# Four memory weight tiles of the mLSTM step as split products instead of full-width products

## The chip, the cores and the metric

The kernel runs on one core of a Trainium2 chip. The metric is the device time of one launch in microseconds (us), the median of several runs. Every time below comes from the runs or from one profiled execution of the kernel before the change.

## What is computed

Two blocks of two layers each, on 256 rows of width 1024, in float32. The change lies in the first layer of the first block. That layer runs a mixer (an SSD half and an mLSTM half side by side, with one output projection `ev_w_out`), then cross-attention to a memory of 256 rows, then a layer of selected experts. For the attention of each layer the memory is normalised and multiplied by `xa_wkv` of that layer, which gives keys and values:

```python
def mem_cross_attention(hn, mem_n, wq, wkv, wo):
    q = (hn @ wq).reshape(bsz, seq, XATTN_HEADS, XATTN_HEAD_DIM)
    k, v = jnp.split(mem_n @ wkv, 2, axis=-1)
    ...
for layer in range(DEPTH):
    hn = rms_norm(h, norm_mix[layer])
    mix = even_mixer(hn, ...) if layer % 2 == 0 else odd_mixer(hn, ...)
    h = h + mix.astype(h.dtype)
    mem_n = rms_norm(mem, norm_mem[layer])
    h = h + mem_cross_attention(rms_norm(h, norm_xattn[layer]), mem_n, xa_wq[layer], xa_wkv[layer], xa_wo[layer])
    h = h + peer_ffn(rms_norm(h, norm_ffn[layer]), ...)
```

The product `mem_n @ xa_wkv` does not depend on the rows `x`, so it can be done at any time before its attention. The part that the change touches is that of layer 1 (kept under the name "01"), done during the mLSTM step of layer 0.

## The kernel before

**Weights.** All weights come in tiles of 1024 x 256 (1 MB, laid out as 128 partitions x 8 chunks x 256 columns) in one fixed order, the list `plan` made by `weight_order`. `feed`, on SyncE's queue, loads them into a ring of four slots (`RING`); the load of tile n waits until tile n - 4 is marked free in `tile_freed`.

**Two ways to multiply.** Most tiles are split: VectorE casts the tile to a rounded format (the high part, in one of two slots, `HIGH`) and writes the difference back into the ring (the low part); TensorE then makes three products for each chunk of 128 rows, high x high, high x low and low x high, each of a 128 x 128 stationary and a 128 x 256 moving operand. The activations are split in the same way; `hT` is the pair of high columns (the memory of `normed_columns`) and low columns (that of `normed`). `split_next` (L437 to 457) splits the next tile in plan order: it waits for the load, and for the tile two splits before it to be free, because there are two slots. Tiles in the set `whole` are left out of that order; they are multiplied as they are, in full float32, one product for each chunk, which stands in the trace as two records.

**Memory tiles** are whole tiles. `begin_memory` (L518) lists for each tile two "sides" (a side is one output of 128 x 256 from eight chunks: a block of keys, for tiles 0 to 3 of `xa_wkv`, or a block of values, for tiles 4 to 7). A side is two units of four chunks. `multiply_side` (L604) makes units, on two banks kept for sides; ScalarE copies each side out (`keep_side`, L625), and SyncE stores it to memory (`store_side`, L592), and feeds the ring behind the store.

**The stretch around the change.** Before the mLSTM step, `columns_out` (L1050) and `rows_out` (L1130) project the normalised rows by four tiles of `ev_w_in` each; VectorE evacuates, splits tiles ahead, and in `rows_out` runs the short convolution in between (`convolve_rest`, L2076). Each column tile of `rows_out` ends with this line, and the block ends when all engines are through:

```python
                    self.split_next(dve, self.taken + 1)
```

Then comes the mLSTM step (`mlstm`, L2018; its block from L2105), written out by hand for each engine. TensorE: 24 head projections; memory tile 0; turns and scores; memory tile 1 and the first side of tile 2; further turns; 20 sums of states and outputs with the other sides between them; both sides of the values' tile 4 around `turn_out(0)` and `turn_out(1)`, which turn the two gated blocks of 128 rows to columns. `turn_out(b)` waits for the four gatings of `gate_out(b)` on VectorE. VectorE has the exponents' sums first, then `wv` (the weighted values, L2373), the two weighted score blocks (L2379), `divide(0)`, then this loop, and behind it `mean(0)`, the corrections of the second block (L2389), `divide(1)`, `gate_out(0)` and the rest:

```python
            while k.splits <= k.taken + 1:
                k.split_next(dve, k.taken + 2)
```

In the kernel before, that loop splits the first two tiles of `ev_w_out`. The output projection itself (`land`, products at L928 to L930) follows the mLSTM step without a new norm. The memory's columns for "01" lie in `gain_row`, fetched from device memory during `rows_out` (`fetch_memory`, L2052).

## Time and profile before

| | |
|---|---|
| median of 3 runs | 3288.23 us (3284.37 to 3289.87) |
| the profiled execution | 3285.75 us; its span 3283.9 us |
| TensorE busy | 2854.2 us, 87% of the span, 17520 matrix products |
| VectorE busy | 2441.1 us, 74% |
| ScalarE busy | 771.0 us, 23% |
| GpSimd busy | 618.8 us, 19% |
| moved by DMA | 868.24 MB, mean 264 GB/s |
| mLSTM step | from 213.84 to 289.02 us |
| split, whole tile | cast 1188 ns and subtraction 2212 ns, means over 243 tiles and quarters |

The shares are means over stages with different limits. A row of a timeline gives start, duration, engine, source line, operation, output <- inputs and a count; "[2.84 <-DVE ...]" says how long the engine was idle before it and what ended that. Matmul records overlap (a product of 256 columns is listed with 0.28 us, but the next one starts 0.11 to 0.12 us later), so rates are read from starts. A window row gives, for a stretch, its length, the busy time of TensorE, its weight loads, VectorE, ScalarE and GpSimd, then the granted clock of TensorE as a share of full speed, the DMA share and GB/s.

### The profile page before, as it was taken

Reading aid. Unit: us, or ns where it says so; the run is one execution under the profiler, and the core shown is the slowest. Engines: PE = TensorE matmul, PEld = TensorE weight load, DVE = VectorE, ACT = ScalarE, POOL = GpSimd, SP = SyncE. Lnnn points to the kernel's source line nnn. Section 1 sums busy time; section 2 is a strip of 40 time slices with the busy share of each in tenths; the row PEclk is TensorE's granted clock in tenths of the full one; section 3 lists DMA queues with packets and bytes.
Section 4 is the critical chain, followed back from the end, with each engine's and each line's share of the span. In section 5 each row is a group of like instructions: output and inputs, shape, how many; then the busy total and the mean of one; then the engine's idle time right before and its main releaser. Section 6 shows DMA issues by size and latency. Waiting matters only on the chain. (4 is left out here: it accounts for less than half of the span.)

```text
span 3283.9 us, 44518 instructions
## 1 busy us (share of the span) xinstructions
PE 2854.2 (87%) x17520; PEld 2248.3 (68%) x17520; DVE 2441.1 (74%) x4651; ACT 771.0 (23%) x1993; POOL 618.8 (19%) x520
## 2 busy tenths in 40 slices
PE   8999987777777889877777777999998999998899
PEld 8889853333333789533333325999887999997898
DVE  7455687777776886877777767878747878877786
ACT  4322222222222343222222222011323001023300
POOL 0000034444444100344444441000000000000000
PEclk9999998888998999988888888999999999999899
DMA  6454699999999637899999996665204666652464
GB/s 211 147 172 155 212 377 419 416 410 419 408 402 421 230 104 237 341 419 417 419 415 399 407 421 253 195 202 162 68 28 154 192 204 185 207 184 87 135 195 148
DMA packets 471089, 868.24 MB, mean 264 GB/s; under 512 B 18912, under 2 KB 399712, under 8 KB 403168
## 3 DMA queue, kind: packets, MB, share of 16 engines
q0 software_dynamic: 73728, 536.90, 39.6%
q1 hardware_dynamic: 396864, 328.24, 31.6%
q8 instruction: 139, 2.28, 0.3%
q14 instruction: 70, 0.57, 0.0%
q10 hardware_dynamic: 288, 0.24, 0.0%
HBM read 855.89 MB, written 9.44 MB: 264 GB/s over the span
## 5 line engine op out<-in xcount | busy, mean ns | idle before, releaser
L2834 PE MATMUL banks<-arena,arena 128*128 128x512 f32 x1744 | 911.6, 681 | 315.7 <-ACT arena L2911 315.7
L2834 PEld LDWEIGHTS banks<-arena,arena 128*128 128x128 f32 x1744 | 370.4, 219 | 838.5 <-issue 448.9
L2792 POOL DMA_INDIRECT arena<-in_peer_uv,arena x512 | 613.8, 1199 | 1310.9 <-PE banks L2834 636.5
L3069 DVE CUSTOM_DVE_ANT_0 arena<-arena,normed 128x1024 f32<-128x1024 f32 x512 | 625.8, 1223 | 226.8 <-DMA arena<-in_peer_uv,arena 224.2
L457 DVE TENSOR_TENSOR weight_ring_part<-weight_ring,weight_high_parts 128x2048 fp32r<-128x2048 f32 (+3 forms) x243 | 537.6, 2212 | 8.3
L3623 PE MATMUL banks<-normed_columns_part,weight_high_parts 128*128 128x256 f32 x1408 | 394.1, 280 | 2.9 <-DVE weight_ring_part L457 2.4
L3624 PE MATMUL banks<-normed_part,weight_high_parts 128*128 128x256 f32 x1408 | 391.8, 278 | 0.0
L3625 PE MATMUL banks<-normed_columns_part,weight_ring_part 128*128 128x256 f32 x1408 | 391.6, 278 | 0.0
L454 DVE CAST weight_high_parts<-weight_ring 128x2048 fp32r<-128x2048 f32 (+3 forms) x243 | 288.6, 1188 | 92.6 <-PE banks L930 64.9
L928 PE MATMUL banks<-weight_high_parts,arena_part 128*128 128x256 f32 x1200 | 337.3, 281 | 7.0 <-PEq L397 3.9
L929 PE MATMUL banks<-weight_ring_part,arena_part 128*128 128x256 f32 x1200 | 334.1, 278 | 0.0
L930 PE MATMUL banks<-weight_high_parts,arena_part 128*128 128x256 f32 x1200 | 334.1, 278 | 0.0
L3623 PEld LDWEIGHTS banks<-normed_columns_part,weight_high_parts 128*128 128x128 f32 x1408 | 267.2, 190 | 4.7 <-DVE weight_ring_part L457 3.2
L3624 PEld LDWEIGHTS banks<-normed_part,weight_high_parts 128*128 128x128 f32 x1408 | 266.5, 189 | 0.1
L3625 PEld LDWEIGHTS banks<-normed_columns_part,weight_ring_part 128*128 128x128 f32 x1408 | 266.2, 189 | 0.0
L1104 PE MATMUL banks<-normed_columns_part,weight_high_parts 128*128 128x256 f32 x816 | 237.6, 291 | 5.0 <-PEq L397 2.5
L928 PEld LDWEIGHTS banks<-weight_high_parts,arena_part 128*128 128x128 f32 x1200 | 226.3, 189 | 8.7 <-issue 4.5
L1105 PE MATMUL banks<-normed_part,weight_high_parts 128*128 128x256 f32 x816 | 231.5, 284 | 0.0
L1106 PE MATMUL banks<-normed_columns_part,weight_ring_part 128*128 128x256 f32 x816 | 231.4, 284 | 0.0
L930 PEld LDWEIGHTS banks<-weight_high_parts,arena_part 128*128 128x128 f32 x1200 | 227.4, 190 | 0.0
L929 PEld LDWEIGHTS banks<-weight_ring_part,arena_part 128*128 128x128 f32 x1200 | 226.1, 188 | 0.2
L2911 ACT ACTIVATE arena<-constants,arena 128x128 f32<-128x128 f32 x436 | 141.7, 391 | 242.9 <-DVE arena L3080 238.6
(606 smaller groups left out, 4265.9 us busy)
## 6 DMA issues: line engine op xcount, KB each, us to landing
weight_ring<-in_ffn_w_gate SPq DMA_DIRECT2D x88, 512.0 KB, 3.7
weight_ring<-in_ffn_w_up SPq DMA_DIRECT2D x88, 512.0 KB, 4.9
weight_ring<-in_ev_w_in SPq DMA_DIRECT2D x33, 1024.0 KB, 5.5
weight_ring<-in_ffn_w_down SPq DMA_DIRECT2D x32, 1024.0 KB, 5.2
weight_ring<-in_od_w_in SPq DMA_DIRECT2D x23, 1024.0 KB, 5.3
weight_ring<-in_peer_wq SPq DMA_DIRECT2D x16, 1024.0 KB, 5.6
weight_ring<-in_xa_wkv SPq DMA_DIRECT2D x13, 1024.0 KB, 5.7
weight_ring<-in_ev_w_out SPq DMA_DIRECT2D x12, 1024.0 KB, 5.4
```

The lines of the kernel that those rows point to most:

```text
L454: dve.tensor_copy(high, w).then_inc(self.split.sem, 1)
L457: dve.tensor_tensor(low, w, high.bitcast(F32), ALU.subtract).then_inc(self.split.sem, 1)
L928: pe.matmul(bank(j, b), high[:, k, x], w_high[:, c, :], start=k == 0, stop=False)
L929: pe.matmul(bank(j, b), high[:, k, x], w_low[:, c, :], start=False, stop=False)
L930: mm = pe.matmul(bank(j, b), low[:, k, x], w_high[:, c, :], start=False, stop=k == kc - 1)
L1104: pe.matmul(bank, w_high[:, c, w], high[:, c, :], start=c == 0, stop=False)
L2792: pool.indirect_dma_start(out=ring[:, slot(i, s), :], out_offset=None, in_=table, in_offset=bass.IndirectOffsetOnAxis(ap=index[:, i % 2, s ...
L2834: mm = pe.matmul(k.ps[:, 2 * b + half, :], diag[:, g % 2, s, :], v, start=n == b * PEER_TOPK, stop=n == last_mixed[b])
L3069: dve.tensor_tensor_reduce(out=ring[:, here, 0:D], in0=ring[:, here, 0:D], in1=k.xn[:, i % NB, :], scale=1.0, scalar=0.0, op0=ALU.mult, op ...
L3623: pe.matmul(bank, w_high[:, c, w], high[:, c, :], start=c == 0, stop=False)
L3624: pe.matmul(bank, w_high[:, c, w], low[:, c, :], start=False, stop=False)
L3625: mm = pe.matmul(bank, w_low[:, c, w], high[:, c, :], start=False, stop=c == KC - 1)
```

## The change

Memory tiles 0 to 3 of layer 1 (all four tiles of keys) leave the set `whole` and join the split order; tile 4 stays whole. `begin_memory` gets the pair `parts`, here `hT`, and `multiply_side` makes three products for each chunk of a tile that is not whole. VectorE writes the memory's high and low parts into `hT` (`normed_columns` and `normed`, which nothing else reads between the projection before and the turns of the output projection), and signals this with two semaphores that another stage owns. TensorE's first side waits for the low part instead of the fetch. Four calls `split_memory(t)` are put between VectorE's operations; each splits tile t if that has not happened yet.

```diff
@@ -314,6 +314,8 @@
         self.sd_normed = self.rw_reader
         self.sd_columns = self.rw_owned
         self.sd_high = self.rw_own
+        self.ml_memory_high = self.sd_rows
+        self.ml_memory_low = self.sd_kept
         self.ft_low = self.rw_turned
         self.ft_key = self.rw_rows
         self.ft_squares = self.rw_grammed
@@ -515,7 +517,7 @@
             pe.wait_ge(self.split.sem, 2 * at + 2)
         return self.tile(self.high, at % HIGH, n), self.tile(self.ring_low, n % RING, n)
 
-    def begin_memory(self, name, memT, tiles=None, first=None):
+    def begin_memory(self, name, memT, tiles=None, first=None, parts=None):
 
         keys, vals = self.kept[name]
         if first is None:
@@ -523,12 +525,12 @@
         half = keys.shape[1] * P // WIDTH
         for at, t in enumerate(range(2 * half) if tiles is None else tiles):
             n = first + at
-            assert n in self.whole
+            rows = memT if n in self.whole else parts
             for j in range(2):
                 if t < half:
-                    self.side.append((n, j, True, memT, keys[:, 2 * t + j, :]))
+                    self.side.append((n, j, True, rows, keys[:, 2 * t + j, :]))
                 else:
-                    self.side.append((n, j, False, memT, vals[:, j, (t - half) * WIDTH:(t - half + 1) * WIDTH]))
+                    self.side.append((n, j, False, rows, vals[:, j, (t - half) * WIDTH:(t - half + 1) * WIDTH]))
             self.tile_freed[n] = (self.side_done, len(self.side))
 
     def begin_late(self, name, memT, tiles, places):
@@ -610,14 +612,23 @@
 
                     pe.wait_ge(self.side_out.sem, s - SIDE_BANKS + 1)
 
-                if n is not None:
+                if n in self.whole:
 
                     pe.wait_ge(self.loaded[n % RING].sem, self.loads(n))
-            w = self.side_place[s] if n is None else self.tile(self.ring, n % RING, n)
             bank, cut = self.ps[:, bank_at + s % SIDE_BANKS, 0:WIDTH], slice(j * P, (j + 1) * P)
-            for c in range(u % 2 * HALF, u % 2 * HALF + HALF):
-                a, b = (w[:, c, cut], xT[:, c, :]) if is_key else (xT[:, c, cut], w[:, c, :])
-                mm = pe.matmul(bank, a, b, start=c == 0, stop=c == KC - 1)
+            chunks = range(u % 2 * HALF, u % 2 * HALF + HALF)
+            if n is not None and n not in self.whole:
+                w_high, w_low = self.weights(pe, n)
+                x_high, x_low = xT
+                for c in chunks:
+                    for w, x, ends in ((w_high, x_high, False), (w_high, x_low, False), (w_low, x_high, c == KC - 1)):
+                        a, b = (w[:, c, cut], x[:, c, :]) if is_key else (x[:, c, cut], w[:, c, :])
+                        mm = pe.matmul(bank, a, b, start=c == 0 and w is w_high and x is x_high, stop=ends)
+            else:
+                w = self.side_place[s] if n is None else self.tile(self.ring, n % RING, n)
+                for c in chunks:
+                    a, b = (w[:, c, cut], xT[:, c, :]) if is_key else (xT[:, c, cut], w[:, c, :])
+                    mm = pe.matmul(bank, a, b, start=c == 0, stop=c == KC - 1)
             if u % 2:
                 mm.then_inc(self.side_done.sem, 1)
                 self.side_done.adds(1)
@@ -1435,7 +1446,9 @@
     add_whole(tiles_of(ins["xa_wkv"][0], 0, 2 * D))
     add(tiles_of(w, 2576, 3600))
     add_streamed(tiles_of(w, 3600, 4624))
-    add_whole(tiles_of(ins["xa_wkv"][1], 0, 2 * D)[0:8 - LATE])
+    memory = tiles_of(ins["xa_wkv"][1], 0, 2 * D)
+    add(memory[0:4])
+    add_whole(memory[4:8 - LATE])
     add_streamed(tiles_of(ins["ev_w_out"][0], 0, D))
     attention(0)
     w = ins["od_w_in"][0]
@@ -2081,7 +2094,7 @@
     k.rows_out(k.hT, [WIDTH] * 4, lambda e, j, b, bank: e.activation(og[:, b, j * WIDTH:(j + 1) * WIDTH], bank, ACT.Sigmoid,
                                                                      scale=k.rs[:, b:b + 1]),
                also=fetch_memory, vector_then=convolve_rest)
-    k.begin_memory("01", memT, range(8 - LATE))
+    k.begin_memory("01", memT, range(8 - LATE), parts=k.hT)
     u0, s0 = k.side_units, k.side_units // 2
     assert k.side_units % 2 == 0
     k.side_units = 2 * len(k.side)
@@ -2168,7 +2181,7 @@
             for n in range(8, 24):
                 project(n)
 
-            pe.wait_ge(k.fetched.sem, k.fetched.total)
+            pe.wait_ge(k.ml_memory_low.sem, k.ml_memory_low.start + 1)
             k.multiply_side(pe, u0, u0 + 4)
 
             pe.wait_ge(k.ml_kept.sem, k.ml_kept.start + 24)
@@ -2340,6 +2353,11 @@
                     t = slice(b * P, (b + 1) * P)
                     dve.scalar_tensor_tensor(low[:, 8 + m, t], column_bank(b, m // 4)[:, m % 4, :], k.col("ml_norm", m),
                                              high[:, 8 + m, t].bitcast(F32), ALU.mult, ALU.subtract).then_inc(k.columns_split.sem, 1)
+
+            def split_memory(t):
+                n = k.side[s0 + 2 * t][0]
+                if k.splits <= n:
+                    k.split_next(dve, n + 1)
             step(dve.tensor_tensor(key_log, gates[:, :, 16:20], bcum, ALU.subtract))
             step(dve.memset(v_ext[:, :, :, DIM:DIM + 1], 1.0))
             settled()
@@ -2367,16 +2385,26 @@
             step(dve.tensor_tensor(decay_prev, decay_prev, peak, ALU.subtract))
             dve.tensor_tensor(bias, bcum, peak, ALU.subtract).then_inc(k.ml_biased.sem, 1)
 
+            dve.wait_ge(k.fetched.sem, k.fetched.total)
+            dve.tensor_copy(k.hT[0], memT).then_inc(k.ml_memory_high.sem, 1)
+
+            dve.wait_ge(k.ml_memory_high.sem, k.ml_memory_high.start + 1)
+            dve.tensor_tensor(k.hT[1], memT, k.hT[0].bitcast(F32), ALU.subtract).then_inc(k.ml_memory_low.sem, 1)
+            split_memory(0)
+            split_memory(1)
+
             dve.wait_ge(k.ml_raised.sem, k.ml_raised.start + 9)
 
             dve.wait_ge(k.ml_kept.sem, k.ml_kept.start + 24)
             dve.tensor_tensor(wv, v_ext[:, 0], bc(w_end, DIM + 1), ALU.mult).then_inc(k.ml_values.sem, 1)
+            split_memory(2)
             for b in range(NB):
 
                 dve.wait_ge(k.ml_scored.sem, k.ml_scored.start + b + 1)
 
                 dve.wait_ge(k.ml_raised.sem, k.ml_raised.start + 9 + H * (b + 1))
                 dve.tensor_tensor(shares[:, b], score_bank(b), shares[:, b], ALU.mult).then_inc(k.ml_weighted.sem, 1)
+            split_memory(3)
             divide(0)
             while k.splits <= k.taken + 1:
                 k.split_next(dve, k.taken + 2)
@@ -2395,7 +2423,7 @@
             gate_out(1)
             keep_rest(0)
             keep_rest(1)
-        for signal, count in ((k.ml_projected, 24), (k.ml_kept, 24), (k.ml_diag, NB), (k.ml_spread, NB), (k.ml_biased, 2),
+        for signal, count in ((k.ml_memory_high, 1), (k.ml_memory_low, 1), (k.ml_projected, 24), (k.ml_kept, 24), (k.ml_diag, NB), (k.ml_spread, NB), (k.ml_biased, 2),
                               (k.ml_raised, 19), (k.ml_turned, 4), (k.ml_rows, 4), (k.ml_scored, NB), (k.ml_weighted, NB),
                               (k.ml_values, 1), (k.ml_summed, 20), (k.ml_sums, 16), (k.ml_inverse, NB), (k.ml_squares, NB * H),
                               (k.ml_mean, NB), (k.ml_root, NB), (k.ml_gated, NB * H), (k.ml_columns, NB), (k.ml_high, NB * 8),
```

On VectorE, at the end of `rows_out`, the kernel before runs as follows (`weight_high_parts` and `weight_ring_part` are the two outputs of a split; L2064 and L2066 are the convolution; the number behind `weights_loaded` is the ring slot):

```order
L454 CAST weight_high_parts<-weight_ring 128x2048 [waits products_ready,weights_loaded2,vector_done]
L457 TENSOR_TENSOR weight_ring_part_49<-weight_ring,weight_high_parts 128x2048 [waits weight_parts_split]
L2064 TENSOR_SCALAR arena_1674<-arena_1670,feature_columns 128x256
L2066 SCALAR_TENSOR_TENSOR arena_1674<-arena_1670,feature_columns,arena_1674 128x256 [waits vector_done] x3
L2064 TENSOR_SCALAR arena_1674<-arena_1670,feature_columns 128x256 [waits vector_done]
...
L397 UNCONDITIONAL_BRANCH [waits vector_done]
L2296 UNCONDITIONAL_BRANCH [waits barrier_Pool_Activation_PE_DVE_SP_release]
```

and the changed kernel:

```order
L456 CAST weight_high_parts<-weight_ring 128x2048 [waits products_ready,weights_loaded2,vector_done]
L459 TENSOR_TENSOR weight_ring_part_49<-weight_ring,weight_high_parts 128x2048 [waits weight_parts_split]
L2077 TENSOR_SCALAR arena_1674<-arena_1670,feature_columns 128x256
L2079 SCALAR_TENSOR_TENSOR arena_1674<-arena_1670,feature_columns,arena_1674 128x256 [waits vector_done] x3
L456 CAST weight_high_parts<-weight_ring 128x2048 [waits products_ready,weights_loaded3,vector_done]
L459 TENSOR_TENSOR weight_ring_part_49<-weight_ring,weight_high_parts 128x2048 [waits weight_parts_split]
L2077 TENSOR_SCALAR arena_1674<-arena_1670,feature_columns 128x256
...
L399 UNCONDITIONAL_BRANCH [waits vector_done]
L2309 UNCONDITIONAL_BRANCH [waits barrier_Pool_Activation_PE_DVE_SP_release]
```

One more split, that of memory tile 0 (slot 3), now stands before the last two convolutions and before the branch at which the block ends.

On VectorE, in the mLSTM step, from the two weighted score blocks to the corrections of the second block, before:

```order
L2379 TENSOR_TENSOR arena_128<-banks,arena_128 128x512 [waits cell_weights_raised,cell_scores_ready] x2
L2311 SCALAR_TENSOR_TENSOR arena_1689<-arena_1682 128x4 [waits cell_sums_kept]
L2315 TENSOR_TENSOR arena_1689<-arena_1689,arena_1688 128x4 [waits cell_weights_raised,vector_done]
L2317 RECIPROCAL arena_1690<-arena_1689 128x4 [waits vector_done]
L454 CAST weight_high_parts<-weight_ring 128x2048 [waits products_ready,weights_loaded0]
L457 TENSOR_TENSOR weight_ring_part_49<-weight_ring,weight_high_parts 128x2048 [waits weight_parts_split]
L454 CAST weight_high_parts<-weight_ring 128x2048 [waits products_ready,weights_loaded1]
L457 TENSOR_TENSOR weight_ring_part_49<-weight_ring,weight_high_parts 128x2048 [waits weight_parts_split]
L2322 TENSOR_SCALAR arena_1691<-arena_1691 128x4 [waits cell_squares_summed]
L2389 SCALAR_TENSOR_TENSOR arena_1682<-banks,arena_1687,arena_1682 128x257 [waits cell_sums_kept,cell_sums_ready] x4
L2311 SCALAR_TENSOR_TENSOR arena_1689<-arena_1682 128x4 [waits cell_sums_kept,vector_done]
L2315 TENSOR_TENSOR arena_1689<-arena_1689,arena_1688 128x4 [waits cell_weights_raised,vector_done]
```

and the changed kernel:

```order
L2406 TENSOR_TENSOR arena_128<-banks,arena_128 128x512 [waits cell_weights_raised,cell_scores_ready] x2
L456 CAST weight_high_parts<-weight_ring 128x2048 [waits side_products_ready,weights_loaded2]
L459 TENSOR_TENSOR weight_ring_part_49<-weight_ring,weight_high_parts 128x2048 [waits weight_parts_split]
L2324 SCALAR_TENSOR_TENSOR arena_1689<-arena_1682 128x4 [waits cell_sums_kept]
L2328 TENSOR_TENSOR arena_1689<-arena_1689,arena_1688 128x4 [waits cell_weights_raised,vector_done]
L2330 RECIPROCAL arena_1690<-arena_1689 128x4 [waits vector_done]
L456 CAST weight_high_parts<-weight_ring 128x2048 [waits side_products_ready,weights_loaded0]
L459 TENSOR_TENSOR weight_ring_part_49<-weight_ring,weight_high_parts 128x2048 [waits weight_parts_split]
L456 CAST weight_high_parts<-weight_ring 128x2048 [waits side_products_ready,weights_loaded1]
L459 TENSOR_TENSOR weight_ring_part_49<-weight_ring,weight_high_parts 128x2048 [waits weight_parts_split]
L2335 TENSOR_SCALAR arena_1691<-arena_1691 128x4 [waits cell_squares_summed]
L2417 SCALAR_TENSOR_TENSOR arena_1682<-banks,arena_1687,arena_1682 128x257 [waits cell_sums_kept,cell_sums_ready] x4
```

A split of tile 3 (slot 2) follows the scores, and both splits of the output projection's tiles (slots 0 and 1) now wait for side products, where they waited for the products of the projection before.

## Rows read from the trace of the kernel before

**Rows 1.** Windows, a stretch of the mLSTM step (columns as told above)
```profile
258.70:289.00 30.30, 30.30 (x154) 26.73 (x153) 15.59 (x36) 16.97 (x52) 0.00 (x0) 1.00 0.38 120
```

**Rows 2.** Timeline of TensorE, mLSTM step, start of the output projection
```profile
213.84 3.69 PE L2122 MATMUL banks<-arena,arena 128*128 128x256 f32 x16 [0.84 <-PEq L397]
217.98 3.72 PE L2122 MATMUL banks<-arena,arena 128*128 128x256 f32 x16 [0.44 <-ACT arena L2220]
...
237.06 7.07 PE L620 MATMUL banks<-gain_row,weight_ring 128*128 128x256 f32 x32
243.97 1.04 PE L2177 MATMUL banks<-constants,arena 128*128 128x128 f32 x8
...
280.44 3.62 PE L620 MATMUL banks<-weight_ring,gain_row 128*128 128x256 f32 x16
283.90 1.04 PE L2155 MATMUL banks<-constants,arena 128*128 128x128 f32 x8
...
289.02 0.37 PE L928 MATMUL banks<-weight_high_parts,arena_part 128*128 128x256 f32 x1
```

**Rows 3.** Timeline of TensorE, split products: first and last of 22 and of 31 chunks
```profile
180.12 0.28 PE L1104 MATMUL banks<-normed_columns_part,weight_high_parts 128*128 128x256 f32 x1
...
187.54 0.28 PE L1104 MATMUL banks<-normed_columns_part,weight_high_parts 128*128 128x256 f32 x1
...
345.31 0.28 PE L1104 MATMUL banks<-normed_columns_part,weight_high_parts 128*128 128x256 f32 x1
...
355.50 0.28 PE L1104 MATMUL banks<-normed_columns_part,weight_high_parts 128*128 128x256 f32 x1
```

**Rows 4.** Timelines of VectorE and ScalarE, the end of `rows_out`
```profile
203.18 1.23 DVE L454 CAST weight_high_parts<-weight_ring 128x2048 fp32r<-128x2048 f32 x1
...
206.65 0.41 DVE L2064 TENSOR_SCALAR arena<-arena,feature_columns 128x256 f32<-128x256 f32 x1
...
208.66 0.41 DVE L2064 TENSOR_SCALAR arena<-arena,feature_columns 128x256 f32<-128x256 f32 x1
...
213.84 0.17 DVE L2343 TENSOR_TENSOR arena<-arena,arena 128x8 f32<-128x8 f32 x1 [1.20 <-PEq L397]
...
213.04 0.47 ACT L2081 ACTIVATE arena<-banks,norm_statistics 128x256 f32<-128x256 f32 x1 [2.35 <-PE banks L1165]
```

**Rows 5.** Timeline of SyncE's queue: requests of weight tiles
```profile
196.07 17.33 SPq L427 DMA_DIRECT2D weight_ring<-in_xa_wkv  x4
...
267.83 0.44 SPq L427 DMA_DIRECT2D weight_ring<-in_ev_w_out  x1
```

**Rows 6.** Timeline of VectorE, mLSTM step
```profile
239.42 1.23 DVE L2373 TENSOR_TENSOR arena<-arena,arena 128x1028 f32<-128x1028 f32 x1 [11.59 <-ACT arena L2223]
...
268.93 0.17 DVE L2311 SCALAR_TENSOR_TENSOR arena<-arena 128x4 f32<-128x4 f32 x1 [19.63 <-ACT arena L2238]
...
273.56 1.23 DVE L454 CAST weight_high_parts<-weight_ring 128x2048 fp32r<-128x2048 f32 x1 [0.60 <-DMA weight_ring<-in_ev_w_out]
...
277.88 0.17 DVE L2322 TENSOR_SCALAR arena<-arena 128x4 f32<-128x4 f32 x1 [0.76 <-ACT arena L2244]
...
280.52 1.68 DVE L2333 SCALAR_TENSOR_TENSOR arena<-arena,arena,arena 128x256 f32<-128x256 f32 x4
```

**Rows 7.** TensorE's stops elsewhere, and the windows behind them
```profile
1222.88 0.36 PE L928 MATMUL banks<-weight_high_parts,arena_part 128*128 128x256 f32 x1 [2.74 <-PEq L397]
1223.00:1227.00 4.00, 4.00 (x22) 4.00 (x23) 0.00 (x0) 0.06 (x1) 0.00 (x0) 0.57 0.00 0
...
2342.80 0.49 PE L4166 MATMUL banks<-constants,arena 128*128 128x128 f32 x2 [4.39 <-PEq L397]
2343.00:2347.00 4.00, 4.00 (x28) 3.67 (x27) 0.40 (x1) 1.19 (x2) 0.00 (x0) 0.57 0.01 2
...
2014.54 1.91 PE L2851 MATMUL banks<-constants,residual 128*128 128x128 f32 x8 [3.96 <-DVE residual L3131]
2015.00:2023.00 8.00, 7.54 (x38) 6.87 (x39) 7.48 (x14) 5.30 (x13) 0.00 (x0) 0.57 0.00 0
```

## The prediction

> **What bounds the kernel.** I read first the table of the page, then the windows of the stretch that the diff touches, then the timelines of TensorE, VectorE and the weight queue in it, and last the stops of TensorE elsewhere. The stretch is short: the mLSTM step runs from 213.84 to 289.02 us of 3283.9 [rows 2], so at most 75 us can change, about 2%. In it TensorE is the limit: from 258.70 to 289.00 us it works 30.30 of 30.30 us, VectorE 15.59 and ScalarE 16.97, at full clock [rows 1]. TensorE's timeline says the same of the earlier part: behind 217.98 us its groups follow each other without a bracket of idle time [rows 2]. What TensorE saves here is therefore saved, unless a new wait takes it back; and what makes it wait is lost whole. After 289.02 us the output projection begins at once, and the cross-attention, the experts and the second block follow in one dependence, so I carry the shift at 289 us unchanged to the end.
>
> **The products (a gain).** Memory tile 0 takes 243.97 - 237.06 = 6.91 us for two sides of eight chunks [rows 2]: 0.432 us for a chunk. A chunk of three rounded products of the same shape takes (187.54 - 180.12) / 21 = 0.353 us in one stretch and (355.50 - 345.31) / 30 = 0.340 us in another, both at full clock [rows 3]. Four tiles have 4 x 2 x 8 = 64 chunks: 64 x (0.432 - 0.353) = 5.0 us to 64 x (0.432 - 0.340) = 5.9 us. Both stretches have this very form (weights stationary, normed columns moving), so I take the middle, 5.5 us. The page "TensorE: Matmul & The Clock Gate" of the Trainium skill (section "Back-to-back issue gap") gives a warm gap of N / 2.4 plus 2.5 ns, 109 ns for 256 columns against the 113 to 118 ns that these rows show; by it the gain would be 6.7 us and the sum below 1.2 us less, but the measured spacing decides.
>
> **The split that comes a step early (a loss).** The diff puts tile 0's split at the head of the mLSTM's VectorE code under an `if`, but `rows_out` ends each column tile with `split_next(dve, self.taken + 1)`, and tile 0 is now in `halved`. So its split stands in the projection before, ahead of the last two convolutions, as the order shows. There VectorE is the last but one to finish: its rows follow without gaps from 203.18 us to 213.84 - 1.20 = 212.64 us, ScalarE's last row ends at 213.04 + 0.47 = 213.51 us, and TensorE starts 0.33 us behind that, at 213.84 us, released by the block's end [rows 2, 4]. A split takes 206.65 - 203.18 = 3.47 us there [rows 4]. Its tile was requested from 196.07 us on [rows 5], and its slot in the high parts is the second projection tile before it, so nothing but the queue holds it. VectorE then ends at 216.11 us, 2.60 us behind ScalarE's old end, and the whole step starts **2.6 us later**. Its cover is only the 0.87 us between the two ends.
>
> TensorE's stop there grows from 0.84 us [rows 2] to 3.44 us. What that does to its clock this place does not show. The nearest rows are a stop of 2.74 us and one of 4.39 us: in the 4 us behind each the granted clock is 0.57 [rows 7], so 4 x 0.43 = 1.7 us of work is lost (part of these microseconds at the 1.2 GHz level, the rest at 2.4). Of it 0.44 us falls into TensorE's wait for ScalarE at 217.98 us [rows 2], which would end anyway: **1.3 us**. Ends: 0, if the clock holds, and 3.0 us, if it stays low as behind 2014.54 us, where 8 us at 0.57 lose 3.4 [rows 7].
>
> **What is hidden.** The two parts of the memory (a cast and a subtraction of the shape of a split, 3.5 us) and tile 1's split (3.5 us) stand before the weighted values, where VectorE idled 11.59 us until 239.42 us [rows 6]; 7.0 us fit. Tile 2's split waits for tile 0's products and stands ahead of the two weightings of the scores: those end about 5.2 us behind tile 0, and TensorE asks for them only after its scores (4.45 us) and three sides of tiles 1 and 2 (8.2 us), 12.6 us behind it. Tile 3's split waits for tile 1; VectorE idled 19.63 us until 268.93 us there [rows 6], and TensorE needs it 11 us behind tile 1. All of these cost nothing; if VectorE were late by more than 7 us the cover would be gone. ScalarE's table loads and copies stay as they are, and no transfer is added.
>
> **The wait that is new (a loss).** The same loop as before then splits the first two tiles of the output projection. With two slots for high parts, the second of them must wait for the tile two before it, which was a projection tile and is now memory tile 3. Its second side is done only at T = 280.44 us of the old clock [rows 2], and the old cast started at 273.56 us, as soon as its load, requested at 267.83 us, was in [rows 5, 6]. Queued behind that cast on VectorE stands all that TensorE's turn of the first block needs: the mean of the squares, the four sums, the divisors, the gating. From the cast to the mean is 3.47 us [rows 4] plus 0.05 for the semaphore, from the mean to the last gating 280.52 + 1.68 - 277.88 = 4.32 us [rows 6]. So the turn is released at T + 7.84 us. TensorE has one more side to do before it, tile 4's, and is there at T + 283.90 - 280.44 = T + 3.46 us [rows 2]. It **stops 4.4 us**, where it did not stop at all. ScalarE's root and second squares hang on the same chain and are ready before TensorE has done the side that follows, so the second turn adds nothing.
>
> Behind that stop the row of the 4.39 us stop is the nearest [rows 7]: **1.7 us** lost to the clock, with the ends 0 and 3.4.
>
> **Sum.** 2.6 + 1.3 - 5.5 + 4.4 + 1.7 = +4.5 us: 3290.3 us against the profiled execution's own 3285.75. That execution lies 2.5 us under the median of the three runs, 3288.23, so on the median's footing it is **3292.7 us**, 0.14% more. A measurement of this kernel tells about 0.2% (6.6 us) from no change, so my forecast is "no change that can be told", on the slow side.
>
> **Rivals.**
> - *The clock holds.* Both stops lie between dense stretches; if neither lowers the clock, the sum is 2.6 - 5.5 + 4.4 = +1.5, 3289.7 us. Against it: the stops at 1222.88 and 2342.80 us, of 2.74 and 4.39 us, both lowered it [rows 7]. 0.15.
> - *The clock stays low for long (slower).* As behind the stop of 3.96 us at 2014.54 us [rows 7]: 2.6 + 3.0 - 5.5 + 4.4 + 3.4 = +7.9, 3296.1 us, over the 0.2%. It decides once the two low stretches together cost over 5.1 us after the 0.44. For it: two stops within 75 us. Against it: behind 2014.54 us TensorE had only transposes and short waits (7.54 of 8 us busy), here it has products without a gap. 0.20.
> - *The new wait does not hold TensorE (a small gain).* If VectorE reached the second output split after tile 3 were done, or the gating did not stand behind it, 2.6 + 1.3 - 5.5 = -1.6, 3286.6 us; if the early split also hid, -5.5, 3282.7 us. For it: TensorE never waited for VectorE there before. Against it: the order names the wait for the side products, and VectorE has nothing else to do from tile 3's own split on. 0.10.
>
> My forecast has the remaining 0.55.
>
> **Range and chances.** Low: the third rival's 3286.6 less a little for runs that differ, 3286.0. High: the second rival's 3296.1 plus 2.8, half the spread of the three runs shown (3284.37 to 3289.87), 3299.0. Slower by over 0.2%: most of the second rival and a seventh of the forecast's share, 0.22. Faster by over 0.2%: 0.04, the far end of the third rival and chance. Same: 0.74.
>
> **What would show it.** TensorE's first row of the mLSTM step near 216.4 us with some 3.4 us idle before it, ended by the block; memory tile 0 in 5.4 to 5.7 us; a stop of 4.4 us before the first turn, ended by VectorE's gating, with VectorE's last cast waiting for TensorE; windows of 4 us behind both stops near 0.57; the output projection starting near 293.5 us instead of 289.02. No stop before the turn would make the forecast wrong, as would a shift at the projection that does not reach the end.

## The result, and the profile after

The changed kernel takes **3302.08 us** (median of 18 runs, 3294.04 to 3311.38) against 3290.9 for the kernel before (18 runs of the same series, 3284.37 to 3300.8). The ratio is 1.0034, with a 95% interval of 1.0025 to 1.0043: 8.2 to 14.2 us slower, 11.2 in the middle. The forecast was 3292.7 us and "no change that can be told"; the time lies above the range, whose end was 3299.0. The profiled execution took 3299.07 us, its span is below.

Page of the changed kernel, parts 1 and 3 (busy time, share and count of each engine; the two queues that carry instructions):

```profile
span 3297.3 us, 44660 instructions
PE 2859.8 (87%) x17584; PEld 2250.1 (68%) x17584; DVE 2457.8 (75%) x4661; ACT 771.1 (23%) x1993; POOL 629.9 (19%) x520
...
q8 instruction: 139, 2.28, 0.3%
q14 instruction: 71, 0.58, 0.1%
```

TensorE has 64 products more than before (17584 to 17520) and 64 weight loads more; a chunk stands there with three records where it stood with two. The time did not go into busy work: PE grew by 5.6 us and the span by 13.4. So I went to the stretch of the change.

Timeline of TensorE in the mLSTM step of the changed kernel, answering to [rows 2]:

```profile
215.46 8.69 PE L2135 MATMUL banks<-arena,arena 128*128 128x256 f32 x32 [4.13 <-PEq L399]
...
239.33 0.47 PE L626 MATMUL banks<-normed_columns_part,weight_high_parts 128*128 128x256 f32 x1
...
245.17 1.04 PE L2190 MATMUL banks<-constants,arena 128*128 128x128 f32 x8
...
285.89 1.97 PE L2168 MATMUL banks<-constants,arena 128*128 128x128 f32 x8 [4.48 <-DVE arena L2346]
...
293.20 0.37 PE L939 MATMUL banks<-weight_high_parts,arena_part 128*128 128x256 f32 x1
```

Its two stops are there, 4.13 us at the head of the step and 4.48 us before the first turn, the second ended by VectorE's gating (L2346). Memory tile 0 takes 245.17 - 239.33 = 5.84 us instead of 6.91. The output projection starts at 293.20 us instead of 289.02.

Windows behind the two stops (length, busy time of the engines, then the granted clock):

```profile
215.46:219.46 4.00, 4.00 (x12) 3.28 (x13) 1.48 (x4) 3.99 (x11) 0.00 (x0) 0.61 0.13 44
285.89:289.89 4.00, 4.00 (x14) 3.55 (x15) 2.19 (x7) 2.56 (x11) 0.00 (x0) 0.50 0.57 196
```

Timeline of VectorE, answering to [rows 4, 6]:

```profile
207.46 1.23 DVE L456 CAST weight_high_parts<-weight_ring 128x2048 fp32r<-128x2048 f32 x1
...
215.46 0.17 DVE L2361 TENSOR_TENSOR arena<-arena,arena 128x8 f32<-128x8 f32 x1 [0.55 <-PEq L399]
...
278.06 1.23 DVE L456 CAST weight_high_parts<-weight_ring 128x2048 fp32r<-128x2048 f32 x1 [6.40 <-PE banks L626]
281.53 0.16 DVE L2335 TENSOR_SCALAR arena<-arena 128x4 f32<-128x4 f32 x1
284.16 1.67 DVE L2346 SCALAR_TENSOR_TENSOR arena<-arena,arena,arena 128x256 f32<-128x256 f32 x4
```

The cast at 207.46 us is tile 0's, early, in the projection before; VectorE is now the engine that ends that stage (0.55 us of idle time before its first row behind it). The cast at 278.06 us is the second output split: it waited 6.40 us for TensorE's last memory side, and the mean and the gating stand behind it. So the step went as foreseen, to +4.2 us. The end is at +13.4 us in these two profiles, so 9 us come from elsewhere.

**Where else.** I set the starts of the same source lines in both traces side by side. From 293 to 2343 us the shift wanders, for the most part between +2 and +7 us; in the RWKV stage (the mixer of the second block's first layer) it jumps. That stage has in it one burst of small products, 32x64 each, and is taken here from its first transposes (2342.80 us in the kernel before) to the first product of the stage behind it (2438.47): 95.7 us before, 103.2 us after. TensorE's long stop put down to issue in that stage, in the timeline of the kernel before:

```profile
2418.50 0.30 PE L4267 MATMUL banks<-arena,normed 32*64 32x64 f32 x6 [1.60 <-issue]
```

and windows behind it, where the clock stays at 1.00:

```profile
2420.92:2423.92 3.00, 2.02 (x32) 1.48 (x32) 0.58 (x3) 0.07 (x1) 0.00 (x0) 1.00 0.00 0
2423.92:2426.92 3.00, 2.21 (x42) 1.98 (x44) 1.79 (x5) 0.00 (x0) 0.00 (x0) 1.00 0.02 5
```

The timeline of the changed kernel has two such stops:

```profile
2424.14 0.27 PE L4312 MATMUL banks<-normed,arena 32*64 32x64 f32 x2 [1.10 <-issue]
2428.16 0.26 PE L4312 MATMUL banks<-normed,arena 32*64 32x64 f32 x1 [1.55 <-issue]
```

and its windows from the second stop on show the clock at half:

```profile
2426.55:2429.55 3.00, 1.45 (x52) 1.27 (x48) 0.00 (x0) 0.22 (x1) 0.00 (x0) 0.58 0.02 5
2429.55:2432.55 3.00, 2.14 (x28) 1.95 (x28) 0.76 (x2) 0.72 (x3) 0.00 (x0) 0.50 0.00 0
2432.55:2435.55 3.00, 2.14 (x28) 1.62 (x26) 1.23 (x3) 0.00 (x0) 0.00 (x0) 0.50 0.00 0
```

The change does not touch this stage. What it moves there is the time at which the stage starts (5.4 us later) and the count of instructions ahead of it.

### The profile page after: what moved, and what is told of

Read it like the earlier page. It is cut to its first block and busy times, and to the rows that moved or that the text cites. A ratio compares the mean times of both kernels' runs of the same rounds, so it can differ in the third digit from the quotient of the medians.

```text
span 3297.3 us, 44660 instructions
## 1 busy us (share of the span) xinstructions
PE 2859.8 (87%) x17584; PEld 2250.1 (68%) x17584; DVE 2457.8 (75%) x4661; ACT 771.1 (23%) x1993; POOL 629.9 (19%) x520
## 3 DMA queue, kind: packets, MB, share of 16 engines
q8 instruction: 139, 2.28, 0.3%
## 5 line engine op out<-in xcount | busy, mean ns | idle before, releaser
L2862 PE MATMUL banks<-arena,arena 128*128 128x512 f32 x1744 | 921.6, 688 | 311.6 <-ACT arena L2939 311.4
L2820 POOL DMA_INDIRECT arena<-in_peer_uv,arena x512 | 624.9, 1221 | 1306.4 <-PE banks L2862 627.4
L459 DVE TENSOR_TENSOR weight_ring_part<-weight_ring,weight_high_parts 128x2048 fp32r<-128x2048 f32 (+3 forms) x247 | 546.7, 2214 | 8.5
```

What stands on the lines that cost most here:

```text
L459: dve.tensor_tensor(low, w, high.bitcast(F32), ALU.subtract).then_inc(self.split.sem, 1)
L2820: pool.indirect_dma_start(out=ring[:, slot(i, s), :], out_offset=None, in_=table, in_offset=bass.IndirectOffsetOnAxis(ap=index[:, i % 2, s ...
L2862: mm = pe.matmul(k.ps[:, 2 * b + half, :], diag[:, g % 2, s, :], v, start=n == b * PEER_TOPK, stop=n == last_mixed[b])
```

## The experiments

Three questions: do the two stops cost what I say; is the second loss tied to the change; and is its cause the place in the instruction stream. Fifteen runs ask them, each with a profile. Ratios are to the kernel before, run beside each on the same chip.

**One stop undone, the other undone, both.** The early split goes back into the mLSTM step with

```diff
-                    self.split_next(dve, self.taken + 1)
+                    self.split_next(dve, self.taken + ahead)
```

and `ahead=0` for this projection alone. The late output split goes behind the gating of the second block of rows with

```diff
-            while k.splits <= k.taken + 1:
-                k.split_next(dve, k.taken + 2)
+            while k.splits <= k.taken:
+                k.split_next(dve, k.taken + 1)
...
+            k.split_next(dve, k.taken + 2)
```

> The change with one thing undone: the projection before the mLSTM step no longer splits memory tile 0 ahead, so that split stands in the mLSTM step behind the memory's two parts. Local theory (the loss is made by the two stops in the step and their clock): the first stop shrinks from 4.13 us to below 1, nothing after it runs at the lower clock, and the time falls by 2.6 + 1.3 = about 4 us against the change, to about 1.0022 of the kernel before. Rival (a loss spread over later stages, that any version with split memory tiles has): the first stop shrinks all the same, and the total stays within 2 us of the change, near 1.0034.

> The change with one thing moved: the split of the output projection's second tile, which waits for memory tile 3, goes behind the gating of both blocks. Local theory: the stop of 4.48 us before the first turn and the low clock behind it (0.50 over 4 us) go, the time falls by 4.4 + 1.7 = about 6 us against the change, to about 1.0016 of the kernel before. Rival (spread loss): the stop goes, the total stays near 1.0034.

> Both of the above: split products stay, both stops go. Local theory without anything else: 5 to 6 us under the kernel before, 0.9984, since only the cheaper products are left. If part of the measured loss of 11 us (0.34%) arises outside the step in any version with split memory tiles: 6 us less of a gain, about 1.000 to 1.001. The two differ by 0.2%.

> The change itself beside the other three on the same chip, and a second profile of it. Local theory: the step again ends some 5 us later against its start, and what the rest of the trace adds or gives back differs from the first profile, in which it added 9 us. Rival: the rest adds about as much again, in the same stages (both expert stages 3 us each, the chain of the second block 7 us).

Measured: 1.0026 (1.0013 to 1.0039), 1.0030 (1.0016 to 1.0044), 1.0004 (0.9991 to 1.0017), and the change again 1.0044 (1.0026 to 1.0061). Timelines of TensorE (head of the step, first turn, output projection), with the early split undone:

```profile
212.80 3.69 PE L2135 MATMUL banks<-arena,arena 128*128 128x256 f32 x16 [0.84 <-PEq L399]
...
282.40 1.97 PE L2168 MATMUL banks<-constants,arena 128*128 128x128 f32 x8 [4.48 <-DVE arena L2346]
...
289.96 0.36 PE L939 MATMUL banks<-weight_high_parts,arena_part 128*128 128x256 f32 x1
```

with the late output split undone:

```profile
214.28 3.06 PE L2135 MATMUL banks<-arena,arena 128*128 128x256 f32 x7 [3.65 <-PEq L399]
...
279.83 1.04 PE L2168 MATMUL banks<-constants,arena 128*128 128x128 f32 x8
...
284.95 0.37 PE L939 MATMUL banks<-weight_high_parts,arena_part 128*128 128x256 f32 x1
```

and with both:

```profile
213.68 3.69 PE L2135 MATMUL banks<-arena,arena 128*128 128x256 f32 x16 [0.84 <-PEq L399]
...
278.36 1.04 PE L2168 MATMUL banks<-constants,arena 128*128 128x128 f32 x8
...
283.48 0.37 PE L939 MATMUL banks<-weight_high_parts,arena_part 128*128 128x256 f32 x1
```

Against the expectations: the early split undone lies between the local theory (1.0022) and its rival (1.0034); the late split undone lies near the rival's 1.0034, with the local theory's 1.0016 at the very end of its interval; both undone lies at the 1.000 to 1.001 that was named for a loss outside the step. Each edit takes its own stop away and leaves the other. The step's length prices the terms: 75.18 us before; 283.48 - 213.68 = 69.80 with both undone, so without the stops the step is 5.4 us shorter; 284.95 - 214.28 = 70.67 with the first stop, so 0.9 us of clock behind it; 289.96 - 212.80 = 77.16 with the second, so 7.4 us, of which 4.48 are the stop and 2.9 the clock. That settles the step. But with both undone the time should be 5.4 us below the kernel before, and it is level: in the RWKV stage all these kernels lose 4.7 to 7.8 us against the profile of before, this one 7.7.

**Luck, or the place in the stream.** The queue q8 reads 139 packets, 2.28 MB in all, so 16.4 KB each. TensorE's records in the kernel before are 35,040 products and weight loads and 496 others, 35,536 in all: 256 for a packet. I counted TensorE's records from the start of each trace. In the profile of before the burst runs from record 20,979 to 21,687, between two waits for data, and its long issue stop is at record 21,441. In the changed kernel it runs from 21,107 to 21,815, and the two stops are at 21,441 and 21,697: the same record again, and the one 256 behind it. Around the start of the second stop a window of q8's reads shows

```profile
q8 instruction: 1, 0.02, 4.5%
```

one packet between 2425.7 and 2427.0 us. In the trace this read ends at 2426.74 us, and the stop ends 1.42 us later, at 2428.16. The 25 such stops of all seventeen profiles (table below) are alike in this: each ends 1.26 to 1.54 us after the end of a read on q8. So the theory: TensorE's instructions come in blocks of 256; in a burst of very short products the engine uses them up faster than they come; 128 records more ahead of the burst put a third block's end into it, and two stops in a row let the clock fall. To shift the records without touching the work, I put 64-column float32 products of the identity with itself in front, whose results are overwritten unread; 32 calls are 64 products and 64 weight loads, 128 records (where they stand at the start, the wait for the constants moves ahead of the wait for x).

```diff
+            for n in range(32):
+                pe.matmul(k.ps[0:64, BANKS // 2, 0:64], k.c("ident")[0:32, 0:64], k.c("ident")[0:32, 0:64], start=True, stop=True)
```

First at the very start of the program:

> The kernel before, run once more with a profile. What is open: behind 2342.8 us every kernel with split memory tiles loses 5 to 8 us more than its mLSTM step explains, in the second block's RWKV stage of 32x64 products; there the profile of before has one long stop put down to issue (1.60 us) and full clock from 2410 to 2437 us, the others two stops and a clock of 0.50 to 0.74 behind the second. Theory (records ahead): TensorE's instructions are read in blocks; the 128 records more ahead of this stage move a block's end into the burst. Then this profile again has one stop and full clock, and the median is 3290 us. Rival (luck): the first profile of before happened to have one stop; then this one has two, with the clock at 0.5 behind them.

> The kernel before with 32 extra 64-column float32 products of the identity with itself at the very start, while TensorE waits for x; each is two products and two weight loads, so 128 records more run ahead of everything else, as many as the change adds, and nothing else is altered. Records ahead: nothing up to 2342 us (the start itself within 1 us), then two issue stops in the RWKV stage, clock 0.5 to 0.74 behind the second, 5 to 8 us more from there to 2440 us: 3295 to 3298 us, ratio 1.0015 to 1.0024. Luck: 3290 us, ratio 1.000 within 0.0005, and stops as in the kernel before's own second profile.

> The version with both waits undone (memory tile 0 split in the mLSTM step, the second output split behind the gate), with the same 32 extra products at the start: 256 records more than before in all, one whole block. Records ahead: the 5.6 us that the products save at 289 us stay, since the RWKV stage has one stop and full clock again: 3283 to 3285.5 us, ratio 0.9980 to 0.9986. Luck, or a cost of the split tiles themselves: as without the extra products, 3290 us, ratio 1.0004.

> The change with the same 32 extra products at the start: 256 records more than before. Records ahead: the loss of 4 to 6 us at the end of the mLSTM step stays, the further loss in the RWKV stage goes: 3294.5 to 3297 us, ratio 1.0014 to 1.0021. Luck, or a cost of the split tiles themselves: 3301 to 3304 us, ratio 1.0034 to 1.0044.

Measured: 0.9997 (0.9985 to 1.0009); 1.0029 (1.0017 to 1.0041); 1.0009 (0.9996 to 1.0023); 1.0047 (1.0030 to 1.0064). All three times with extra products miss, since these were not hidden. TensorE at the start of the kernel before with them:

```profile
4.99 7.09 PE L1491 MATMUL banks<-constants 32*64 32x64 f32 x64 [4.99 <-DMA constants<-in_consts]
12.01 3.67 PE L725 MATMUL banks<-constants,residual 128*128 128x128 f32 x16
```

The first transposes stood at 5.97 us before, so 6.0 us are lost here. The RWKV stage, which does not see the start, answers as expected (table below): two stops and 102.9 us with 128 records more, one stop and 96.2 and 96.7 us with 256. But the kernel before, again, with its one stop, shows a fallen clock behind it this time and 100.3 us. Part of it is luck, then.

So the extra products went where TensorE waits anyway, eight behind each of four row groups near the end of the second expert stage:

```diff
                 mix(g)
+                if l and len(groups) - 8 <= g < len(groups) - 4:
+                    pe.wait_ge(k.scores_read.sem, k.scores_read.start + HB)
+                    for n in range(8):
...
```

(sixteen a group for 256 records; the added wait is the same in both).

> The kernel before with 32 extra 64-column float32 products of the identity, eight behind each of four row groups near the end of the second expert stage, where TensorE waits 4.5 us for every group: 128 records more ahead of the second block's RWKV stage, at no cost of their own if the waits cover them (32 of them took 7.1 us in all at the start, so 1.8 us a group). The RWKV stage is taken from its first transposes (2342.8 us in before's profile) to the first product of the stage behind it (2438.5): 95.7 and 100.3 us in the two profiles of before, 102.9 to 103.4 us with 128 records more, 96.3 and 96.7 us with 256 more. Records ahead: 102 to 104 us, two issue stops; the time 2.5 to 7 us above the kernel before, ratio 1.0008 to 1.0021. Luck: 95 to 100 us and ratio 1.000.

> The same with 64 extra products, sixteen a group: 256 records more, one whole block, and the control for the extra products themselves. Records ahead: RWKV stage 95 to 100 us as in before, ratio 1.000 within 0.0006. If the extra products cost something of their own: what the RWKV stage does not show, up to 3 us.

> The version with both waits undone, with the 32 extra products in the expert stage: 256 records more than before ahead of the RWKV stage, and nothing moved at the start. Records ahead: 5.6 us saved at the end of the mLSTM step, RWKV stage 95 to 98 us, the time 5 to 9 us below the kernel before, ratio 0.9973 to 0.9985. Luck, or a cost of the split tiles themselves: ratio 1.0004 as without the extra products.

> The change with the same 32 extra products in the expert stage. Records ahead: 4 to 6 us lost at the end of the mLSTM step, RWKV stage 95 to 98 us, ratio 1.0010 to 1.0020. Luck, or a cost of the split tiles themselves: ratio 1.0034 to 1.0044, as without them.

Measured: 1.0018 (1.0004 to 1.0031); 0.9985 (0.9972 to 0.9998); 0.9985 (0.9970 to 1.0000); 1.0021 (1.0004 to 1.0037). The first is as expected, the third and fourth at the edge of it; the fourth's RWKV stage took 100.6 us, where 95 to 98 was expected. The control missed: 1.000 was expected, and its interval excludes that. Perhaps the extra products help by themselves; the last three runs ask this.

> Both waits undone and 64 extra products in the expert stage: 128 + 256 = 384 records more than before, the place of 128 in a block. Records ahead: RWKV stage 100 to 104 us with two issue stops, the time as for both waits undone without extra products: ratio 0.9995 to 1.0012. If it is the extra products that help (the control with 256 of them stood at 0.9985): RWKV stage whatever, ratio 0.997 to 0.9990.

> Both waits undone with 32 extra products, the same text as x_both_undone_idle128, beside its counterpart with 64. Records ahead: 3 to 6 us below that counterpart, ratio to the kernel before 0.9973 to 0.9990. If the products' gain of 5.6 us does not reach the end: ratio 1.000 within 0.0007, RWKV stage 95 to 98 us all the same.

> The kernel before with 64 extra products, the same text as x_before_idle256. Records ahead: ratio 1.000 within 0.0008 (0.9985 was the scatter of one series). If the extra products help by themselves: 0.9980 to 0.9990 again.

Measured: 1.0009 (0.9998 to 1.0020); 0.9990 (0.9981 to 0.9998); 1.0008 (0.9996 to 1.0020). The control now stands at the other side of 1, so its 0.9985 was scatter and not help. With both waits undone, 64 extra products instead of 32 cost 3294.75 - 3289.15 = 5.6 us; the control shows that extra products in that idle stretch cost nothing of this size, so the place in the stream is what is left. Stops put down to issue in the burst, from TensorE's timeline of both waits undone with 32 extra products (the second of its two runs), then with 64:

```profile
2413.26 0.30 PE L4301 MATMUL banks<-arena,normed 32*64 32x64 f32 x6 [1.56 <-issue]
```

```profile
2422.10 0.27 PE L4318 MATMUL banks<-normed,arena 32*64 32x64 f32 x2 [1.04 <-issue]
2425.57 0.26 PE L4318 MATMUL banks<-normed,arena 32*64 32x64 f32 x1 [1.00 <-issue]
```

All profiles of the RWKV stage together (records ahead of it, against the kernel before, as a place in a block of 256; stage length in us; whether the granted clock fell to half within 4 us behind the first stop, or held for the next 18):

| kernel | place | block ends with a stop | length | clock |
|---|---|---|---|---|
| before / again | 0 | one | 95.7 / 100.3 | held / fell |
| before, 256 more in the expert stage, twice | 0 | one | 95.7 / 100.4 | held / fell |
| both undone, 128 more at the start | 0 | one | 96.2 | held |
| both undone, 128 more in the expert stage, twice | 0 | one | 96.9 / 100.2 | held / fell |
| change, 128 more at the start / in the expert stage | 0 | one | 96.7 / 100.6 | held / fell |
| before, 128 more at the start / in the expert stage | 128 | two | 102.9 / 102.9 | fell / fell |
| change / again | 128 | two | 103.2 / 100.4 | fell / fell |
| early split undone / late split undone | 128 | two | 100.4 / 103.5 | fell / fell |
| both undone / with 256 more in the expert stage | 128 | two | 103.4 / 100.1 | fell / fell |

Nine profiles with one stop: mean 98.1 us, and the clock held in five. Eight with two stops: mean 102.1 us, and it fell in every one, at the time of the second stop. In all seventeen the stops are at records 21,441, 21,697 and 21,953, which lie 256 apart; with 256 records more the burst starts at 21,235, passes 21,441 without a stop, and stops at 21,697. With the products at the start one wait less stands on record and the burst comes one record sooner; the stop keeps its count and falls on the next instruction. So the first block's end inside the burst costs nothing, the later ones do. The kernel before stands at both places here, and so do the change and the version with both waits undone; in this stage the place decides, not the kernel. That is shown by the stops and the lengths. The medians agree, but alone they would be thin: the two series of the control differ by 0.0023. Less firm is the share of the clock in it: eight falls of eight against four of nine are few. In the five profiles with two stops that took 102.9 to 103.5 us the clock then stayed at half for 13.7 us, in the three of 100.1 to 100.4 us for 6.8. Why it falls or holds behind the same single stop stays open; so does how far ahead the blocks are read.

Both waits undone with 128 records more is the version that beats both kernels: 0.9985 and 0.9990 in its two runs, 3 to 5 us below the kernel before by the ratios, 2.0 and 2.9 us by the medians. The intervals end at 1.0000 and 0.9998, so the gain is small and only just told from none.

## Why the prediction was wrong

- *TensorE bounds the step.* Right: with both waits undone the step shrinks by 5.4 us, nearly all of the 5.5 forecast.
- *Products, -5.5 us.* Right in the sum, with some luck: -5.4 us, and 69.7 to 70.1 us for the step in all five profiles with both waits undone against 75.2 in the six of the kernel before. But a chunk was taken too cheap: memory tile 0 took 5.65 to 5.85 us in the profiles, where 5.4 to 5.7 was forecast, and the eight sides of the split tiles together save only 4.3 to 4.7 us of it. The rest lies between the sides and the groups of products around them, about 0.2 us in each place, which I had not counted.
- *Early split, +2.6 us.* Right, nearly in size too. From TensorE's first product of the projection before to its first of the step it is 213.84 - 190.15 = 23.69 us before and 215.46 - 188.96 = 26.50 us with the change, so +2.8 (23.2 to 24.5 us in the six profiles of the kernel before, 26.5 in all five with the early split); of the 3.47 us of the split 0.66 was covered, where I had 0.87. The first rows of that projection, before and after:

```profile
190.15 0.36 PE L1163 MATMUL banks<-weight_high_parts,normed_columns_part 128*128 128x256 f32 x1 [2.09 <-PEq L397]
188.96 0.36 PE L1174 MATMUL banks<-weight_high_parts,normed_columns_part 128*128 128x256 f32 x1 [2.94 <-PEq L399]
```

  The projection began 1.2 us earlier in this profile, so the step starts at 215.46 us and not at 216.4. The stop grew by 3.3 us, from 0.84 to 4.13, because TensorE was also through with its part of the projection 0.5 us sooner; in the run that keeps this stop alone it was 3.65 us, 2.8 more than before.
- *Clock behind it, +1.3 us.* Window at 0.61; 0.9 us by the run with this stop alone.
- *New wait, +4.4 us.* Right: 4.48 us, ended by the gating, with the cast behind 6.40 us of waiting.
- *Clock behind it, +1.7 us.* Mis-sized: the window is at 0.50 throughout, and the run with this stop alone gives 2.9 us, near the upper end of 3.4.
- *Sum, +4.5 us at the end of the step.* The three profiles of the change whose start is not altered show +4.2, +5.9 and +3.5 us.
- **"I carry the shift at 289 us unchanged to the end."** This step failed. I took the later stages for a chain that a shift only moves. But 128 records more stand ahead of them, and the RWKV stage at 2343 us depends on where these records lie: by the table +4.0 us in the mean, and by the medians of kernels that differ in nothing else 5.6 us (both undone, 256 against 128 more) and 8.3 us (before, 128 against 256 more; this pair contains the low control).
- *The base.* I set the sum against the median of three runs, 3288.23 us; the longer series has 3290.9. The profiled run of before was a favourable one, too: 3285.75 us, with the clock held in the RWKV stage.

Put together: 3290.9 + 4.5 + 4.0 = 3299.4 us, 8.5 of the 11.2 us measured. That is inside the interval of the difference (8.2 to 14.2 us), but the 2.7 us left are not scatter alone. I set every median against the same sum: what its step changes, 4.0 us where its place is 128, and 6.0 us where the extra products stand at the start. The eleven medians of kernels with split tiles all lie above their sums, by 1.2 to 6.4 us and 3.5 in the mean; the late split undone is the farthest, 8.7 us measured against 2.3. The five of the kernel before, with and without extra products, lie between 2.6 below and 1.7 above. So some 3 us go with the split tiles and stand neither in the step nor in the RWKV stage. In the profiles (eleven with split tiles, six without) the two expert stages, 447 to 1091 and 1361 to 2005 us of the kernel before, are longer by 1.7 and 2.1 us in the mean, and the stretch from 3000 to 3200 us by 2.4, each with an error of 0.6 to 0.9; other stretches give a little back. What causes this stays open: "unchanged to the end" failed for this part too, and no run here says why.

The rival "the clock stays low for long" came nearest (3296.1 us) and was right for the second stop, but what took the kernel past the end of the range stands behind the step.

## What to carry to other kernels

Price an added instruction twice: once where it stands, and once for every later burst of very short instructions, whose block ends it moves. One such burst was measured here; count the records ahead of one and look for the stops put down to issue before you say that a shift is carried through. And before you blame an edit for a loss far behind it, put the same number of idle instructions into the old kernel: that separates what the edit does from where it moves the rest.

## What the runs showed of the hardware

- TensorE's instructions are read during the run, in packets of 16.4 KB, 256 records each, and in a burst of 32x64 products (some 700 records in about 10 us) the engine outruns them: stops of 0.9 to 1.9 us at the same record counts in all seventeen profiles, each ended 1.26 to 1.54 us after a packet was read. The Trainium skill, "Trainium Architecture — The Big Picture", section "The software stack", gives an instruction 64 bytes and has the streams brought into each engine's instruction memory when the program is loaded. The size agrees with the rows (16.4 KB / 64 bytes = 256). The reads here go on during the run, 139 of them.
- The same burst with the same single stop kept its clock in five profiles and lost it in four, which makes 95.7 to 96.9 or 100.2 to 100.6 us. The Trainium skill, "TensorE: Matmul & The Clock Gate", section "What's actually happening", says that the gate's own rhythm runs freely and does not start with the kernel; that would give such a scatter, but no run here shows the cause.
- A product of 64 columns of float32 and its weight load took 7.09 / 64 = 0.11 us at the start of the program, with TensorE idle for 4.99 us before, and 2.07 / 32 = 0.065 us in the waits of the expert stage.
